# Squares taken earlier, and attention heads interleaved with the projections before and after them

### What is the reference?

```python
def rms_norm(x, g):
    y = x * lax.rsqrt(jnp.mean(x * x, axis=-1, keepdims=True) + EPS)
    return y * g

q = (h @ w_q).reshape(b, s, N_HEADS, 2, HEAD_DIM) * HEAD_DIM ** -0.5
scores = jnp.einsum("bqhcd,bkhcd->bhcqk", qb, k)
p = jax.nn.softmax(jnp.where(causal, scores, -jnp.inf), axis=-1)
a = p[:, :, 0] - lam * p[:, :, 1]
o = jnp.einsum("bhqk,bkhe->bqhe", a, v)            # per head, 128 wide
m = (rms_norm(o, g_subln) * (1.0 - lambda_init)).reshape(b, s, D_MODEL) @ w_o
x = x + rms_norm(m, g[3])
f = (jax.nn.silu(h2 @ w_gate) * (h2 @ w_up)) @ w_down      # h2 = rms_norm(x, g[4])
```

### What was edited?

The square of the first row block is taken as soon as its `x` is there, ahead of its split, and the one of the second between the two halves of its split; the first full step of a feed-forward block (g = 1) takes its row blocks one after the other, so that it waits for the first alone. In the attention the mask enters by a matmul of the identity into the bank of the scores, the maxima are taken from there (negated in the same instruction), and the exponentials read the bank. The division by the first map's sum moves from the combination to the copy of the values. Scores, transposes and values of the heads stand between the parts of the q linear (`q_block`: one k and one row block, three matmuls) and of the `w_o` linear (`o_blocks`), and the norm of the heads goes by pairs of heads.

```diff
+        SQUARES = [("pre0", 0), ("pre0", 1)]
+        for i, name in enumerate(("pre1", "pre2", "pre3", "pre5", "pre6", "pre7")):
+            for t in range(TT):
+                SQUARES += [(f"post{i}", t), (name, t)]
+        SQUARES += [("pre8", 0), ("pre8", 1), ("final", 0), ("final", 1)]
+        def order(name, t=1):
+            return SQUARES.index(("pre3" if name == "pre4" else name, t)) + 1
...
+        ident_r, mask_r = hflat[:, 0:P], hflat[:, P:4 * P]
+        rden8 = small[:, 0:32].rearrange("p (h c q) -> p h c q", h=8, c=2)
+        def score_banks(h):
+            return DD[:, 2:4, :] if h % 2 == 0 else GU[:, :, :]
...
+            def x_half(dst, e, half, first_k, last, d=0, done=None, read=None, rows=False):
                 s, m = e.slot, e.cols
                 pe.wait_ge(lo_done[s], d + e.raw_before + 1)
                 wh, wl = view(whi[s], e), view(wlo[s], e)
-                order = [(k, t) for t in range(TT) for k in range(4)] if last else \
-                        [(k, t) for k in range(4) for t in range(TT)]
-                for i, (k, t) in enumerate(order):
+                seq = [(k, t) for t in range(TT) for k in range(4)] if last or rows else \
+                      [(k, t) for k in range(4) for t in range(TT)]
+                for i, (k, t) in enumerate(seq):
                     kk, ts = first_k + k, slice(t * P, (t + 1) * P)
-                    if read and i < 2 and read[1]:
+                    if read and k == 0 and read[1]:
                         pe.wait_ge(read[0][t], read[1])
...
                 def step(g, at, d=0, static=True):
                     es = ent[at:at + per]
-                    for t in range(TT):
-                        pe.wait_ge(gu_used[t], d + gu0 + g)
-                    x_half(gu_banks, es[0], 0, 0, False, d=d)
+                    if g == 1:
+                        x_half(gu_banks, es[0], 0, 0, False, read=(gu_used, gu0 + 1), rows=True)
+                    else:
+                        for t in range(TT):
+                            pe.wait_ge(gu_used[t], d + gu0 + g)
+                        x_half(gu_banks, es[0], 0, 0, False, d=d)
...
+                def scores(h):
+                    if h >= 2:
+                        pe.wait_ge(ate_done, h - 1)
+                    banks = score_banks(h)
+                    for c in range(2):
+                        pe.matmul(banks[:, c, 0:3 * P], ident_r, mask_r, start=True, stop=False, skip_group_check=True)
+                    for c in range(2):
+                        cs = slice(64 * c, 64 * c + 64)
+                        for qi in range(TT):
+                            mm = pe.matmul(banks[:, c, keys(qi)], qT[cs, h, qi * P:(qi + 1) * P],
+                                           kT[cs, h, 0:(qi + 1) * P], start=False, stop=True, skip_group_check=True)
+                    mm.then_inc(ats_ready, 1)
+                def probs_t(h):
+                    pe.wait_ge(a_ready, h + 1)
+                    bank_transposes(0, [(j * P, psc[:, h % 2, j * P:(j + 1) * P]) for j in range(3)])
+                def values(h):
+                    b, hs = h % 2, slice(h * P, (h + 1) * P)
+                    pe.wait_ge(t_used[0], turn(base, f"T{h}"))
+                    pe.wait_ge(t_used[1], n.t[1])
+                    pe.matmul(TB[:, 1, 0:P], at[:, b, 0:P], vtok[:, 0, hs], start=True, stop=True)
+                    pe.matmul(TB[:, 1, P:2 * P], at[:, b, P:2 * P], vtok[:, 0, hs], start=True, stop=False)
+                    pe.matmul(TB[:, 1, P:2 * P], at[:, b, 2 * P:3 * P], vtok[:, 1, hs], start=False, stop=True)\
+                        .then_inc(t_ready[1], 1)
+                    n.t[1] += 1
...
                     post_sq(i, 1, last)
-                for b in range(2):
-                    prep_bank(PRE[pre], 1, b)
-                split_to(seg[then] + 3)
+                    split_to(seg[then] + 3)
+                prep_bank(PRE[pre], 1, 0)
                 if pre != "pre4":
                     if n.x:
                         act.wait_ge(x_ready, 4 * n.x)
-                    sumsq(pre, 0)
+                    sumsq(pre, 1)
+                prep_bank(PRE[pre], 1, 1)
                 split_to(seg[then] + 4)
-                if pre != "pre4":
-                    sumsq(pre, 1)
...
                 split_to(seg[then] + 2)
+                act.wait_ge(x_ready, 4 * (n.x - 1) + 2)
+                sumsq(pre, 0)
...
                     split_to(seg[then] + 2)
+                    act.wait_ge(x_ready, 4 * (n.x - 1) + 2)
+                    sumsq(pre_next, 0)
...
             def act_attention():
...
+                def exps(h):
+                    b, banks = h % 2, score_banks(h)
+                    if h >= 2:
+                        act.wait_ge(a_ready, h - 1)
+                    act.wait_ge(atm_ready, h + 1)
+                    for c in range(2):
+                        for qi in range(TT):
+                            e = nc.scalar.activation(sm[:, b, c, keys(qi)], banks[:, c, keys(qi)], ACT.Exp,
+                                                     bias=nmx[:, b, c, qi:qi + 1], accum_out=den[:, b, c, qi:qi + 1])
+                    e.then_inc(ate_done, 1)
+                def probs(h):
+                    act.wait_ge(t_ready[0], turn(base, f"T{h}"))
+                    if h >= 2:
+                        act.wait_ge(t_ready[1], turn(base, f"V{h - 2}"))
+                    nc.scalar.activation(at[:, h % 2, 0:3 * P], TB[:, 0, 0:3 * P], ACT.Copy).then_inc(t_used[0], 1)
+                def result(h):
+                    act.wait_ge(t_ready[1], turn(base, f"V{h}"))
+                    for t in range(TT):
+                        ins = nc.scalar.activation(otok[:, t, h * P:(h + 1) * P], TB[:, 1, t * P:(t + 1) * P], ACT.Copy,
+                                                   scale=rden8[:, h, 0, t:t + 1])
+                    ins.then_inc(t_used[1], 1)
...
             def dve_attention():
...
+                def maxima(h):
+                    b, banks = h % 2, score_banks(h)
+                    if h >= 2:
+                        dve.wait_ge(ate_done, h - 1)
+                    dve.wait_ge(ats_ready, h + 1)
+                    for qi in range(TT):
+                        ins = nc.vector.tensor_reduce(nmx[:, b, :, qi], banks[:, :, keys(qi)], AX.X, ALU.max, negate=True)
+                    ins.then_inc(atm_ready, 1)
+                def combine(h):
+                    b = h % 2
+                    dve.wait_ge(ate_done, h + 1)
+                    chain(nc.vector.reciprocal(rden8[:, h, :, :], den[:, b, :, :]))
+                    chain(nc.vector.scalar_tensor_tensor(out=rl[:, b, :], in0=den[:, b, 0, :], scalar=nlam, in1=rden8[:, h, 1, :],
+                                                         op0=ALU.mult, op1=ALU.mult))
+                    if h >= 2:
+                        dve.wait_ge(t_ready[0], turn(base, f"T{h - 2}"))
+                    for qi in range(TT):
+                        ins = nc.vector.scalar_tensor_tensor(
+                            out=psc[:, b, keys(qi)], in0=sm[:, b, 1, keys(qi)], scalar=rl[:, b, qi:qi + 1],
+                            in1=sm[:, b, 0, keys(qi)], op0=ALU.mult, op1=ALU.add)
+                    ins.then_inc(a_ready, 1)
...
```

More of the change, by code:

```diff
@@ L830, in pe_attention @@
             def pe_attention():
[L831 to L857, removed]
@@ new lines, in pe_attention, with q_block @@
+                base = list(n.t)
+                q0, q1 = ent[n.next:n.next + 2]
+                es = [ent[n.next + 2:n.next + 4], ent[n.next + 4:n.next + 6]]
+                n.next += 6
+                def q_block(k, t):
+                    e, ts = (q0, q1)[k // 4], slice(t * P, (t + 1) * P)
+                    if k == 0:
+                        pe.wait_ge(d_used[t], n.d)
+                    if k % 4 == 0 and t == 0:
+                        pe.wait_ge(lo_done[e.slot], e.raw_before + 1)
+                    wh, wl = view(whi[e.slot], e), view(wlo[e.slot], e)
+                    mm = mm3(DD[:, t, :], xh[:, k, ts], xl[:, k, ts], wh[:, k % 4, :], wl[:, k % 4, :],
+                             start=(k == 0), stop=(k == 7))
+                    if k == 7 and t == 0:
+                        mm.then_inc(d_ready, 1)
+                    if k % 4 == 3 and t == 1:
+                        mm.then_inc(used[e.slot], 1)
@@ new lines, in q_blocks, with o_blocks @@
+                def q_blocks(lo_k, hi_k):
+                    for k in range(lo_k, hi_k):
+                        for t in range(TT):
+                            q_block(k, t)
+                def o_blocks(nn, t, ks):
+                    ts = slice(t * P, (t + 1) * P)
+                    for k in ks:
+                        e = es[k // 4][nn]
+                        pe.wait_ge(lo_done[e.slot], e.raw_before + 1)
+                        wh, wl = view(whi[e.slot], e), view(wlo[e.slot], e)
+                        mm = mm3(DD[:, 2 * t + nn, :], xh[:, k, ts], xl[:, k, ts], wh[:, k % 4, :], wl[:, k % 4, :],
```

(248 more changed lines are left out.)

81 lines of the change are left out of this document (45 added, 36 removed).

### What did one profiled run look like?

How to read it: one execution, slowest core, us unless ns; L and a number is a source line. 1 busy time by engine, 2 the same in 40 slices (tenths; PEclk the granted TensorE clock), 3 DMA queues, 4 the chain that set the end, 5 groups by cost and what they waited for, 6 DMA issues and landing times.

```text
span 1509.6 us, 17327 instructions
## 1 busy us (share of the span) xinstructions
PE 1409.0 (93%) x6508; PEld 1150.7 (76%) x6508; DVE 833.4 (55%) x939; ACT 683.5 (45%) x864; POOL 49.6 (3%) x95
## 2 busy tenths in 40 slices
PE   5999999989999999999965899999999968999997
PEld 4888878878888778888744788887787647778886
DVE  4445567664455754555666645456676174665553
ACT  5344455454444544444454534445652354354442
POOL 1000010010000100000100100001000000000000
PEclk9999999999999999999977899999999877999999
DMA  7555646636557535566420455564554311455550
GB/s 260 167 194 175 215 153 212 206 112 186 189 181 243 165 130 191 178 195 234 154 85 1 141 169 192 182 212 157 200 180 130 112 56 56 167 196 180 182 181 28
DMA packets 160157, 247.10 MB, mean 164 GB/s; under 512 B 9006, under 2 KB 104424, under 8 KB 160104
## 3 DMA queue, kind: packets, MB, share of 16 engines
q1 hardware_dynamic: 159824, 246.28, 49.1%
q10 hardware_dynamic: 280, 0.10, 0.0%
HBM read 245.30 MB, written 1.05 MB: 163 GB/s over the span
## 4 chain that ended last, share of the span: by engine, by line
PE 85%; DVE 7%; ACT 5%; issue 2%; POOL 1%; DMA 0%; ACTq 0%; POOLq 0%; DVEq 0%
PE GU L483 16%; PE GU L485 15%; PE GU L484 15%; PE DD L483 11%; PE DD L485 10%; PE DD L484 10%; PE TB L520 2%; DVE wlo L1507 2%; ACT whi L1088 2%; PE TB L656 2%; ACT xh L1100 1%; DVE xl L1522 1%; PE DD L935 1%; DVE sm L1757 1%; ACT junk L1108 1%
## 5 line engine op out<-in xcount | busy, mean ns | idle before, releaser
L1507 DVE TENSOR_TENSOR wlo<-raw,whi 128x2048 fp32r<-128x2048 f32 (+1 forms) x226 | 513.1, 2282 | 268.4 <-ACT whi L1088 268.3
L1088 ACT ACTIVATE whi<-raw 128x2048 fp32r<-128x2048 f32 (+1 forms) x226 | 429.4, 1909 | 169.1 <-PE DD L485 166.3
L483 PE MATMUL GU<-whi,xh 128*128 128x512 f32 (+1 forms) x1088 | 436.1, 401 | 23.6 <-DVE hid L1622 11.6
L485 PE MATMUL GU<-whi,xl 128*128 128x512 f32 (+1 forms) x1088 | 427.5, 393 | 0.0
L484 PE MATMUL GU<-wlo,xh 128*128 128x512 f32 (+1 forms) x1088 | 427.4, 393 | 0.0
L483 PEld LDWEIGHTS GU<-whi,xh 128*128 128x128 f32 x1088 | 207.8, 191 | 72.1 <-issue 17.6
L485 PEld LDWEIGHTS GU<-whi,xl 128*128 128x128 f32 x1088 | 207.5, 191 | 44.2
L484 PEld LDWEIGHTS GU<-wlo,xh 128*128 128x128 f32 x1088 | 208.1, 191 | 40.5
L483 PE MATMUL DD<-whi,hth 128*128 128x512 f32 x496 | 194.8, 393 | 0.0
L485 PE MATMUL DD<-whi,htl 128*128 128x512 f32 x496 | 193.2, 390 | 0.0
L484 PE MATMUL DD<-wlo,hth 128*128 128x512 f32 x496 | 193.0, 389 | 0.0
(11 more groups left out here) (252 smaller groups left out, 952.1 us busy)
## 6 DMA issues: line engine op xcount, KB each, us to landing
raw<-in_w_ffn_gate SPq DMA_DIRECT2D x88, 512.0 KB, 4.0
raw<-in_w_ffn_up SPq DMA_DIRECT2D x88, 512.0 KB, 5.0
raw<-in_w_ffn_down SPq DMA_DIRECT2D x88, 512.0 KB, 4.3
raw<-in_w_ff SPq DMA_DIRECT2D x64, 512.0 KB, 4.3
raw<-in_w_in SPq DMA_DIRECT2D x40, 512.0 KB, 4.5
raw<-in_w_conv_in SPq DMA_DIRECT2D x24, 512.0 KB, 4.7
raw<-in_w_kv SPq DMA_DIRECT2D x16, 512.0 KB, 4.8
raw<-in_w_conv_out SPq DMA_DIRECT2D x8, 512.0 KB, 4.9
```

What stands on the lines that cost most here:

```text
L483: pe.matmul(dst, h, w_h, start=start, stop=False)
L485: return pe.matmul(dst, l, w_h, start=False, stop=stop)
L1088: nc.scalar.activation(whi[s][:, 0:size], raw[s][:, 0:size], ACT.Copy).then_inc(hi_done[s], 1)
L1507: nc.vector.tensor_tensor(wlo[s][:, 0:size], raw[s][:, 0:size], whi[s][:, 0:size].bitcast(F32), ALU.subtract).then_inc(lo_done[s], 1)
```

### How fast was the old version?

| what | value |
|---|---|
| time, median of 3 runs | 1511.43 us (1509.64 to 1511.87) |
| the profiled execution: own time, span | 1511.35 us, 1509.6 us |
| TensorE busy, VectorE busy, ScalarE busy | 1409.0, 833.4, 683.5 us (93%, 55%, 45%) |
| mean granted TensorE clock | 0.963 |
| DMA share of 16 engines, traffic | 49.1%, 247.10 MB |
| the chain that ended last | PE 85%, DVE 7%, ACT 5% |
| pieces of that chain: a matmul of 512 columns at full clock, a square of one row block | 0.23, 1.20 us |

### What was predicted before the run?

TensorE's idle time and clock loss between the attention's linears capped that gain at 39.6 us. From 1511.4 us, 28 us for the attention and 12 us for the squares came off: 1471 us, range 1455 to 1490.

### What happened to the run time?

The edit saved 3.3% of the run time.

The changed kernel takes 1459.31 us (median of 4 runs, 1458.5 to 1463.02), beside 1511.24 us for the kernel before in the same series: ratio 0.9665, 95% interval 0.9653 to 0.9677, so 51.9 us less. The forecast was 1471 us.

What follows compares the result with a forecast made beforehand.

Steps and rivals of the forecast that it cites:

- the term of the attention: Stretch between the attention's two linears: weaving q and o linears between heads, with lighter VectorE work, gains 28 us.
- The ceiling of the attention: Between the attention's two linears: at most 39.6 of 68.0 us can come back; mask products give back 2.7 us.
- In-order stalls keep a quarter of the ceiling: Woven attention: engines stalling in program order keep a quarter of the recoverable time, leaving 28 us gained.
- VectorE's lighter work ends the wait for the combined probabilities: Attention heads: without mask add, sign change and second-map scaling, the psc wait, 13.4 us in 7 times, should mostly go.
- ScalarE becomes the next limit: Attention's eight heads: ScalarE's exponentials take 20.2 us, with its copies and weight splits between them in program order.
- The squares, 12 us net of 22.6: Feed-forward entries: early squares save 11.6 us of hid waits and 11 us of clock; delayed operand copies leave 12 us.
- The way to a slower end: Attention and entries: heads chained at about 9 us each, 72 us for eight, squares delaying entries; about 1520 us; slower 0.04.

### Why was the prediction right, and where a step missed?

The change took the kernel from 1511.2 to 1459.3 us, 51.9 us less. The main cause is the attention, 33.7 us when it alone is changed: blocks of the q and `w_o` linears now fill TensorE's waits between the heads (with TensorE's order alone put back the kernel took 1478.8 us, 19.4 us more), and VectorE's work per head is lighter (with its old work alone put back 1469.3 us, 10.0 us more; with both put back 1488.9 us, 29.6 us more). The earlier squares are the second cause: alone they gave 17.2 us (1494.4 us).

- **The forecast as a whole**: 1471 us, 40 us of gain, range 1455 to 1490. The direction and the range held; the gain was under-sized by 12 us: by 5.7 us in the term of the attention and by 5.2 us in that of the squares, by the runs that change one of them alone.
- **The ceiling of the attention**: idle time of TensorE plus what its busy time loses to the clock, 39.6 us in the 68 us of the heads, their norm and the first waits of the `w_o` linear, less 2.7 us for the mask products. That reading held: idle time and clock are what came back. With the attention alone changed, idle time between the third and the fourth feed-forward block fell from 36.3 to 10.0 us and the clock rose from 0.84 to 0.97.
- **In-order stalls keep a quarter of the ceiling, 28 us gained**: mis-sized. The attention alone gave 33.7 of the 36.9 us that were left of the ceiling, so a tenth was kept, or a seventh if the 2.5 us are counted that a clock of 0.88 cost between 830 and 851 us before, behind the 68 us. In the woven order TensorE idles for only 5 us of 74 us between the start of the q linear and the head of the fourth block, and its clock never falls there.
- **VectorE's lighter work ends the wait for the combined probabilities (`psc`), 13.4 us before**: held, with help from the weave. No such wait of the attention is left. With VectorE's old work and TensorE's old order back it is 9.1 us; the lighter work alone takes it to 2.3 us, the woven order alone to 5.9 us.
- **"ScalarE becomes the next limit"**: wrong. In the woven stretch (73.6 us) TensorE is busy for 68.5 us, VectorE for 56.9 and ScalarE for 49.4. The limit is TensorE itself, and VectorE stands next: 12.6 us of work given back to it cost 10.0 us of time. The sum of the exponentials was right (20.2 us forecast, 20.6 in the changed kernel), but ScalarE's other work there was not set beside VectorE's: in the 52 us of the heads before, VectorE was busy for 42.6 us and ScalarE for 29.7. That the quarter was too much for this reason is a reading of the busy sums; no run changed ScalarE's work.
- **The squares, 12 us net of 22.6** (11.6 us of waits for the hidden activations and 11 us of clock behind them, less a delay of the operand copies): mis-sized, 17.2 us measured, and in both directions. The waits went as forecast (11.6 to 1.2 us), and with them one of 3.1 us in the last feed-forward block that had not been counted. Nor did the clock give 2.7 us at each of four entries: it gave 2.4 us at the start, some 1.6 at the second block, nothing at the third, and at the last entry it cost about a microsecond; in the profiled execution with the squares alone changed, TensorE's busy time fell by 2.7 us in all and its idle time by 12.0. The loss set against it, a square of 1.2 us ahead of the operand copies at every entry, hardly appeared: the wait for the copies rose from 8.1 to 8.9 us in all. ScalarE had been waiting at these places for TensorE's transposes, by the trace 48.5 us in 17 times before and 35.3 us in 10 times with the squares alone changed. Two terms that were too large were set against each other, so that 12 us came as near to 17.2 as it did is in part luck.
- **The way to a slower end**, heads that wait for each other without overlap, some 1520 us: it did not happen. Even with all of the q and `w_o` products taken out of the waits, and VectorE's old work back, the kernel took 1488.9 us and not 1520.

### What carries over to other kernels?

When TensorE idles in a stage that hangs on a chain of the other engines, look for matmuls that are ready just before and just after it: cut into blocks of a few matmuls and put where TensorE would wait, they paid the idle time (11.8 us here) and the clock that the idle time cost (6.7 us) together. Estimate such a gain from idle time plus clock loss, then take off only what the next fullest engine cannot fit in, reckoned from the busy sums of all engines in the new stretch; here that showed VectorE, not ScalarE. This way of sizing is drawn from this one case. A delay on an engine costs little where the trace shows that engine waiting at that place anyway: the squares moved ahead of the operand copies, 1.2 us each, raised TensorE's wait for the copies by 0.8 us in all.

### What did the runs show of the hardware?

The clock costs time only while TensorE works. With TensorE's order put back (q ahead of the heads, the `w_o` products behind them), the granted clock was at its lower level (0.50, 1.2 GHz) from 760.1 to 770.3 and from 790.9 to 801.1 us, 20.4 us in all. TensorE was busy for 13.3 us of these, and half of that, 6.65 us, is what the same matmuls took longer than in the changed kernel (6.7 us). The Trainium skill, page "TensorE: Matmul & The Clock Gate", section "Terms", puts the penalty at the throttled time times the share of pulses that is held back; taken over all 20.4 us that would be some 10 us as an estimate. The trace has less, because TensorE idled for 7.1 of them.

The mask as a product of the identity, accumulated into the bank of the scores ahead of them, takes less time than the add by VectorE, which took 0.96 us per head before. The chain of waits of the changed kernel has the two products of a head in 0.34 or 0.35 us, 0.17 us each, in four of the seven heads that it shows, as forecast from the matmul of 512 columns; in the other three they take 0.45 to 0.62 us. One of the four:

```profile
774.42 0.35 PE GU L906 x2
774.77 0.86 PE GU L910 x8
```

The scores themselves (L910), eight instructions of 64 rows, take 0.86 us per head.
